# Delta rule: one block for decay, inverse and U/W, with only the transposed inverse updated by products

## The diff under test

Four things are done. Decay, inverse and U/W become one block, in which the first level is made beside the decay matrices. `XI` is no longer updated by a product: after each update of `XT`, TensorE turns it and ScalarE copies the result to `XI`. GpSimd does the scaling of V and K between its masked blocks. The two gate products over 8 columns become one over 40 padded columns. `XT` moves to the gate rows' memory; the level masks are loaded one block earlier, and the gate rows during the scan.

```diff
@@ gates
-                for g in range(2):
-                    x = slice(8 * g, 8 * g + 8)
-                    for k in range(KD):
-                        mm = split_matmul(pe, bank[6 + g][0:8, :], (wgh[:, k, x], wg[:, k, x]), (hT[:, k, :], catT[:, k, :]), k == 0, k == KD - 1)
+                for k in range(KD):
+                    mm = split_matmul(pe, bank[6][0:GP, :], (wgh[:, k, :], wgl[:, k, :]), (hT[:, k, :], catT[:, k, :]), k == 0, k == KD - 1)
...
@@ second products and the new turn
-                        if l < LEVELS - 1:
-                            pe.matmul(of_pair(quad(4 + 2 * (m % 2))[:, h, :], l, d), XT[:, g, hs], of_pair(T1[:, g, hs], l, d), start=True, stop=True)
-                        mm = pe.matmul(of_pair(quad(5 + 2 * (m % 2))[:, h, :], l, 1 - d), T1[:, g, hs], of_pair(XT[:, g, hs], l, 1 - d), start=True, stop=True)
+                        mm = pe.matmul(of_pair(quad(4 + m % 2)[:, h, :], l, side), T1[:, g, hs], of_pair(XT[:, g, hs], l, side), start=True, stop=True)
...
+                def turn_back(m):
+                    pe.wait_ge(s_up, m + 1)
+                    if m < 2:
+                        pe.wait_ge(*((s_dt, 8), (s_x0, 8))[m])
+                    else:
+                        pe.wait_ge(s_xi, m - 1)
+                    for h in range(4):
+                        mm = pe.transpose(quad(6 + m % 2)[:, h, :], XT[:, group(m % 8), h * P:h * P + P], ident)
+                    mm.then_inc(s_r, 1)
...
@@ TensorE's order in the merged block (N_UP = 48, N_BACK = 40, AHEAD = 5)
+                for p in range(8):
+                    decay(p)
+                    if p % 2 == 0:
+                        keys(p // 2)
+                    if p >= 2:
+                        first_turn(p - 2)
+                first_turn(6)
+                for j in range(3):
+                    first(j)
+                first_turn(7)
+                for j in range(3, AHEAD):
+                    first(j)
+                for m in range(N_UP):
+                    second(m)
+                    if 1 <= m <= N_BACK:
+                        turn_back(m - 1)
+                    if m + AHEAD < N_UP:
+                        first(m + AHEAD)
+                    if m >= N_BACK + 2:
+                        u_and_w(m - N_BACK - 2)
+                u_and_w(6)
+                u_and_w(7)
...
@@ ScalarE
+                def inverse(m):
+                    act.wait_ge(s_r, m + 1)
+                    act.activation(XI[:, group(m % 8), :], bank[6 + m % 2][:, :], ACT.Copy).then_inc(s_xi, 1)
...
@@ VectorE
+                for p in range(8):
+                    g = group(p)
+                    dve.wait_ge(s_dt, p + 1)
+                    dve.wait_ge(s_pa, p // 2 + 1)
+                    dve.tensor_tensor(AT[:, g, :], bank[2 + p // 2 % 2][:, :], DT[:, p % 2, :], ALU.mult).then_inc(s_am, 1)
+                    dve.wait_ge(s_pq, p // 2 + 1)
+                    dve.tensor_tensor(QA[:, g, :], bank[4 + p // 2 % 2][:, :], DT[:, p % 2, :], ALU.mult).then_inc(s_qm, 1)
+                    if p:
+                        first_xt(p - 1)
...
+                for m in range(N_UP):
+                    l, g = m // 8 + 1, group(m % 8)
+                    dve.wait_ge(s_b, m + 1)
+                    x = of_pair(XT[:, g, :], l, 1 - g // 4)
+                    dve.tensor_tensor(x, x, of_pair(bank[4 + m % 2][:, :], l, 1 - g // 4), ALU.subtract).then_inc(s_up, 1)
+                    if m % 2 and m + 8 < N_UP:
+                        level_block(dve, m + 8).then_inc(s_btd, 1)
+                    if m >= N_BACK + 3:
+                        w_copy(m - N_BACK - 3)
...
@@ GpSimd (masked blocks of level 0, then of the levels with side work between)
+                for p in range(8):
+                    pool.wait_ge(s_am, p + 1)
+                    if p >= 4:
+                        pool.wait_ge(s_xt0, p - 3)
+                    masked(pool, 0, p, p % 4).then_inc(s_bt0, 1)
+                for j in range(0, N_UP, 2):
+                    level_block(pool, j).then_inc(s_bt, 1)
...
+                    if 4 <= j < 44:
+                        side_work(j // 2 - 2)
```

More of the change, by code:

```diff
@@ L591, in build @@
         graw = catT[0:16, 4:8, :]
-        wgh = small[:, 256:384].rearrange("p (k n) -> p k n", k=KD)
+        GP = 40
+        wgl, wgh = (cut(a, KD, GP) for a in (8192, 8192 + KD * GP))
+        s_wgz = sem("gate_w_padded")
         s_wi = s_wi0
@@ L636, in _ @@
                 pool.tensor_scalar(RQ2, RQ2, 1.0 / P, None, ALU.mult).then_inc(s_rl, 1)
+                pool.wait_ge(s_pj, made[WCH - 3])
+                pool.memset(rounded(wgh).bitcast(F32), 0.0)
+                pool.memset(rounded(wgl).bitcast(F32), 0.0).then_inc(s_wgz, 1)
             @block.tensor
@@ L712, in split @@
                         act.wait_ge(s_wg, 16)
-                        high(act, wgh, wg[:, :, :]).then_inc(s_ih, 1)
+                        act.wait_ge(s_wgz, 1)
+                        for g in range(2):
+                            ins = high(act, wgh[:, :, 32 * g:32 * g + 8], wg[:, :, 8 * g:8 * g + 8])
+                        ins.then_inc(s_ih, 1)
                 def conv_silu(q):
@@ L737, in split @@
                         dve.wait_ge(s_ih, p + 1)
-                        v, hi = (WR[p % NWR], WRH[p % NWR]) if p < WCH else (wg[:, :, :], wgh)
-                        low(dve, v, hi).then_inc(s_il, 1)
+                    if p < WCH:
+                        low(dve, WR[p % NWR], WRH[p % NWR]).then_inc(s_il, 1)
+                    elif p == WCH:
+                        for g in range(2):
+                            hi = wgh[:, :, 32 * g:32 * g + 8]
+                            ins = dve.tensor_tensor(rounded(wgl[:, :, 32 * g:32 * g + 8]), wg[:, :, 8 * g:8 * g + 8], rounded(hi).bitcast(F32), ALU.subtract)
+                        ins.then_inc(s_il, 1)
                 def convolve_pair(q):
@@ L931, in build @@
         KT, VT = cut(0, T, 512), cut(2048, T, 512)
+        LMT = cut(4096, 2, LEVELS, P)
+        s_lm = sem("dn_level_masks")
         s_gt, s_gcp, s_cs, s_m, s_ln, s_bi, s_ex, s_kv, s_kva, s_kvv = (sem(f"dn_cols_{x}") for x in
@@ L937, in _ @@
             def _(sp):
-                sp.wait_ge(s_g_out, 32 * ada_gates_made(len(GROUPS) - 1))
-                for n, (l, j, v) in enumerate(((0, 0, 0), (0, 1, 0), (1, 0, 0), (1, 1, 0), (0, 0, 1), (0, 1, 1))):
-                    sp.dma_start(G[:, n, :], gate_dram[l, j, v:v + 1, :].to_broadcast([P, D])).then_inc(s_g_in, 16)
+                sp.dma_start(LMT, t["levels"]).then_inc(s_lm, 16)
             @block.tensor
@@ L1011, in build @@
         DT = cut(12288, 2, 512)
[L1012 to L1063, removed]
@@ L1069, in build @@
-        XI, XT = cut(8192, 8, 512), cut(16480, 8, 512)
-        T1 = hT[:, :, :]
[L1071 to L1126, removed]
-                        if l < LEVELS - 1:
-                            pe.matmul(of_pair(quad(4 + 2 * (m % 2))[:, h, :], l, d), XT[:, g, hs], of_pair(T1[:, g, hs], l, d), start=True, stop=True)
-                        mm = pe.matmul(of_pair(quad(5 + 2 * (m % 2))[:, h, :], l, 1 - d), T1[:, g, hs], of_pair(XT[:, g, hs], l, 1 - d), start=True, stop=True)
[L1130 to L1133, removed]
-                for l in range(1, LEVELS):
-                    for g in range(8 + 3):
-                        if g < 8:
-                            second(l, g)
-                        if g >= 3 and l + 1 < LEVELS:
-                            first(l + 1, g - 3)
-            @block.scalar
-            def _(act):
-                for n in range(8, 8 * LEVELS):
-                    act.wait_ge(s_a, n + 1)
-                    act.activation(T1[:, n % 8, :], bank[n % 4][:, :], ACT.Copy).then_inc(s_t1, 1)
-            @block.vector
-            def _(dve):
-                def odd_blocks(l, groups):
-                    for g in groups if l < LEVELS else ():
-                        level_block(dve, 8 * l + g).then_inc(s_btd, 1)
-                for g in range(8):
-                    dve.wait_ge(s_bt, g + 1)
-                    dve.tensor_tensor(heads(XT[:, g, :], 4), ident.rearrange("p (a c) -> p a c", a=1).to_broadcast([P, 4, P]),
-                                      heads(BT[:, g % 4, :], 4), ALU.subtract).then_inc(s_xt0, 1)
-                    dve.wait_ge(s_a, g + 1)
-                    dve.tensor_tensor(heads(XI[:, g, :], 4), ident.rearrange("p (a c) -> p a c", a=1).to_broadcast([P, 4, P]),
-                                      quad(g % 4), ALU.subtract).then_inc(s_x0, 1)
-                odd_blocks(1, (1, 3, 5, 7))
-                for m in range(8 * (LEVELS - 1)):
-                    l, g = m // 8 + 1, m % 8
-                    dve.wait_ge(s_b, m + 1)
-                    if l < LEVELS - 1:
-                        x = of_pair(XI[:, g, :], l, g // 4)
-                        dve.tensor_tensor(x, x, of_pair(bank[4 + 2 * (m % 2)][:, :], l, g // 4), ALU.subtract)
-                    x = of_pair(XT[:, g, :], l, 1 - g // 4)
```

(231 more changed lines are left out.)

3 lines of the change are left out of this document (1 added, 2 removed).

## The program it belongs to

```python
decay = exp(where(incl, gc[:, None] - gc[None, :], -inf))
a_low = where(strict, (k * beta) @ k.T * decay, 0)
sol = triangular_solve(a_low + I, concat([v * beta, k * beta * exp(gc)]))   # u, w
attn = (q @ k.T) * decay
# then a scan over the chunks with u, w, attn
```

## Baseline

| | |
|---|---|
| median of 3 runs | 2246.08 us (2243.09 to 2248.1) |
| profiled execution | 2245.01 us, span 2243.2 us |
| TensorE (PE) busy | 2073.1 us, 92% |
| VectorE (DVE) busy | 1433.0 us, 64% |
| ScalarE (ACT) busy | 1123.7 us, 50% |
| GpSimd (POOL) busy | 209.0 us, 9% |
| mean granted TensorE clock | 0.964 |

### Profiler output for the unedited kernel

The page is one execution under the profiler, slowest core; times in us unless marked ns, Lnnn a source line. Parts: engine busy times, 40 slices in busy tenths (PEclk is TensorE's granted clock), DMA queues, the critical chain, the costliest instruction groups (busy, mean ns, idle before and its releaser), DMA issues. The chain is left out here.

```text
span 2243.2 us, 27424 instructions
## 1 busy us (share of the span) xinstructions
PE 2073.1 (92%) x10862; PEld 1695.9 (76%) x10862; DVE 1433.0 (64%) x1421; ACT 1123.7 (50%) x1258; POOL 209.0 (9%) x222
## 2 busy tenths in 40 slices
PE   3999988997899999989977899999999999999994
PEld 2667558997688888878666688888788878888883
DVE  3552276346632232356866688888889888888884
ACT  3221253211532232253435577777778777777773
POOL 0101013224100000014321000000000000000001
PEclk8999999999899999999997999999999999999997
DMA  8667312000257332323004899999999999999993
GB/s 313 236 246 295 131 49 69 1 1 35 79 168 243 106 103 75 113 77 95 1 18 171 295 376 372 370 377 377 367 374 375 382 364 375 375 382 367 379 367 143
DMA packets 246375, 507.14 MB, mean 226 GB/s; under 512 B 11998, under 2 KB 80791, under 8 KB 239847
## 3 DMA queue, kind: packets, MB, share of 16 engines
q1 hardware_dynamic: 242791, 491.17, 60.7%
q0 software_dynamic: 3456, 14.16, 1.7%
HBM read 485.34 MB, written 19.96 MB: 225 GB/s over the span
## 5 line engine op out<-in xcount | busy, mean ns | idle before, releaser
L136 DVE TENSOR_TENSOR arena_r<-arena,arena_r 128x2048 fp32r<-128x2048 f32 (+2 forms) x456 | 928.3, 2049 | 341.4 <-ACT arena_r L132 340.6
L132 ACT ACTIVATE arena_r<-arena 128x2048 fp32r<-128x2048 f32 (+2 forms) x456 | 779.0, 1722 | 320.9 <-DMA arena<-in_moe_w 236.4
L2475 PE MATMUL bank<-arena_r,gate_rows_r 128*128 128x512 f32 x896 | 350.7, 391 | 0.0
L141 PE MATMUL bank<-hT_r,arena_r 128*128 128x512 f32 (+1 forms) x688 | 262.7, 382 | 15.7 <-DVE arena_r L136 13.1
L2473 PE MATMUL bank<-arena_r,arena_r 128*128 128x512 f32 x672 | 267.0, 397 | 0.0
L2474 PE MATMUL bank<-arena_r,arena_r 128*128 128x512 f32 x672 | 261.5, 389 | 0.0
L142 PE MATMUL bank<-catT_r,arena_r 128*128 128x512 f32 (+1 forms) x688 | 260.2, 378 | 0.0
L143 PE MATMUL bank<-hT_r,arena_r 128*128 128x512 f32 (+1 forms) x688 | 260.1, 378 | 0.0
L2475 PEld LDWEIGHTS bank<-arena_r,gate_rows_r 128*128 128x128 f32 x896 | 169.0, 189 | 36.3
L2504 PE MATMUL bank<-arena_r,hT_r 128*128 128x512 f32 x448 | 177.9, 397 | 9.7 <-DVE catT_r L2597 9.2
L2505 PE MATMUL bank<-arena_r,hT_r 128*128 128x512 f32 x448 | 174.7, 390 | 0.0
(11 more groups left out here) (404 smaller groups left out, 2976.1 us busy)
## 6 DMA issues: line engine op xcount, KB each, us to landing
arena<-in_moe_w SPq DMA_DIRECT2D x336, 1024.0 KB, 6.0
gate_rows<-in_ada_w SPq DMA_DIRECT2D x40, 1024.0 KB, 7.6
arena<-in_ffn_w SPq DMA_DIRECT2D x44, 512.0 KB, 5.3
arena<-in_ev_w_in SPq DMA_DIRECT2D x14, 1024.0 KB, 5.4
arena<-in_ffn_w SPq DMA_DIRECT2D x11, 1024.0 KB, 4.8
arena<-in_od_w_in SPq DMA_DIRECT2D x9, 1024.0 KB, 5.3
arena<-in_ada_w SPq DMA_DIRECT2D x8, 1024.0 KB, 17.4
expert_rows_in<-ada_bias_rows SPq DMA_DIRECT2D x8, 1024.0 KB, 7.3
```

The costliest lines, as they stand in the source:

```text
L132: return act.activation(rounded(hi), v, ACT.Copy)
L136: return dve.tensor_tensor(rounded(v), v, rounded(hi).bitcast(F32), ALU.subtract)
L141: pe.matmul(acc, xh_, wh_, start=start, stop=False)
L2475: mm = pe.matmul(out_bank, lo, wh[:, k, :], start=False, stop=(kk == KD - 1))
```

## On the chip

Change in run time: -1.4%.

| | before | after |
|---|---|---|
| median beside each other | 2246.66 us (4 runs) | 2214.52 us (4 runs, 2210.87 to 2215.45) |
| span of the profiled execution | 2243.2 us | 2212.4 us |
| TensorE (PE) busy | 2073.1 us | 2040.8 us |
| VectorE (DVE) busy | 1433.0 us | 1413.0 us |
| ScalarE (ACT) busy | 1123.7 us | 1152.1 us |

The ratio is 0.9859, with a 95% interval of 0.9844 to 0.9874: 32.1 us faster. ScalarE's extra 28 us are 48 copies of 0.60 us, one behind each group's four turns.

The account below looks back on a forecast made before the run. TensorE, back to back in the inverse, was taken as the limit. The merged block was to save 35 us and the gate product 5.6 us, together 40 us: 2206 us, range 2195 to 2219.

Parts of the forecast that it names:

- The main cause: Inverse: TensorE back to back, 20 instructions a step for 24, 2.24 us for 2.68, in 40 steps.
- The rest of the block: Decay, inverse and U/W merged into one block: 144 us instead of 178.7, 35 us less.
- the front: Merged block until the first second product: 29 us, with decay and keys 16.4 us and a drain of some 7 us.
- The turns and masks: Start of the merged block: they run beside decay and keys, which stay at 16.4 us as before.
- the drain: Merged block, between decay and keys and the first second product: some 7 us.
- What follows the front: Merged block: 90 us for 40 full steps, 24 us for the last level with U/W, 1 us of copies.
- The clock as the way to slower: Merged block: TensorE's new waits lower its clock, 114 us of products become about 200, kernel near 2290 us; chance 2%.
- GpSimd as the milder way to slower: Inverse: GpSimd's side work in 20 pairs of steps makes each pair wait 1 us, kernel 2226 us.
- The gate product: Ahead of the attention: 24 matmuls remain of 48, so 5.6 us go, on the path.

Follow-up runs that it names:

- the delta block alone: The changed kernel with the two gate products of before put back: 2223.37 us, ratio 0.9899 to the kernel before.

## Looking back

### Why the prediction was right, and where it was off

The prediction was 2206 us with a range of 2195 to 2219, faster with 0.97. The kernel took 2214.52 us against 2246.66. Direction and range hold. The gain was forecast as 40 us and was 32.1 us, and 28.8 and 33.2 us when the changed kernel was measured twice more beside the kernel before.

**The main cause holds: TensorE's instruction count.** The prediction said that in the inverse TensorE is back to back, so a step of 20 instructions replaces one of 24, 2.24 us for 2.68. The step measured 2.18 us. With the product for XI put back in the otherwise changed kernel, the step was 2.68 us again and the kernel took 2235.8 us, against 2216.0 us for the changed kernel beside it. From the first second product to the scan this run needed 132.50 us and the changed kernel 112.36 us: 20.1 us, 40 steps of 0.50 us. TensorE was busy for 70.00 of 70 us in both. That is the largest piece of the gain.

**The rest of the block.** Decay, inverse and U/W were to take 144 us instead of 178.7. They took 147.6 us in two traces of the changed kernel and 145.1 us in a third, against 179.7 and 177.6 us before, a gain of 30 to 35 us. Of it, 3.0 to 3.4 us are left behind the first second product beside the shorter step; there U/W now stands between the last products and a block end is gone. The other 7 to 11 us lie ahead of it, where level 0 now stands beside the decay matrices and another block end is gone. No run takes these apart.

**The term that was too small: the front.** The prediction counted 29 us until the first second product; it was 35.2 us in two traces and 32.7 us in a third. The parts that it names, 16.4 us of decay and keys and a drain of some 7 us, add up to 23.4 us; it does not say what the other 5.6 us are. Both named parts were longer.

- The turns and masks were to run beside the decay matrices. But the turns stand between the decay groups in TensorE's order and wait there for VectorE's first XT, by 0.94, 0.71 and 0.52 us in three rows. The last decay group's products begin 20.35 us after the decay's first matmul, and 15.34 us before the change: 5.0 us more.
- Behind that, the drain took 13.8 us, and 11.3 us in the third trace (an estimate: the front less 16.4 and 5.0 us). TensorE stands idle for up to 2.49 us between short bursts there, and then a stretch runs at the lower level of its granted clock, 1.2 GHz (0.50 in the window from 364 to 368 us of the first trace, 1.00 in the third): 16 first-product instructions took 3.78 us, and 2.05 us in the other execution of the same kernel. The two fronts are 2.5 us apart by it.

VectorE's first XT took 1.38 us, and 0.68 us when VectorE made the masked blocks of level 0 itself. It had waited for GpSimd's masked block, which ended 0.55 us before it. The Trainium skill ("SBUF — State Buffer", section "Terms") says of the port pair that VectorE and GpSimd share that it is exclusive for a whole instruction and the loser "fully blocks". The trace agrees: 1.38 us against 0.68 us. That this wait lengthened the front is not shown: with the masked blocks on VectorE the front took 32.24 us, against 32.71 us in the unaltered kernel's third trace.

What follows the front was counted as 115 us and took 112.4 us, so 2.6 us of the error were made up by luck of sign.

**The clock as the way to slower.** The prediction feared the lower level for the whole merged block. It came for a few us in the drain. It can also come at the scan's start: from the scan's memset to GpSimd's next instruction 39.3 or 40.9 us pass. Both values occurred in the kernel before and in the changed one, so this is no cost of the change. From the first second product to the scan the changed kernel took 112.36 us in each trace.

**GpSimd as the milder way to slower.** The prediction feared that GpSimd's side work would make TensorE wait 1 us in each pair of steps. It did not: TensorE was busy for 70.00 of 70 us in the inverse, and GpSimd idled 2.08 us before a masked block of the later levels.

**The gate product.** Its 5.6 us were nearly right for its place: with two gate products put back, 12.62 us passed from the first of them to the attention, and 7.23 us with one, 5.4 us less.

**What the sum left out: a lead need not reach the end whole.** The prediction added up what each stage saves and took the remaining 1,700 us as fixed. In the traces the gate product and the block together gave 37.3 us in the mean, 3 us less than forecast; the block's front is what was missing. Three traces of the changed kernel lead the two of before by 34 to 42 us at the start of the expert layer's weight stream, 36.9 us in the mean. At the end the same traces are 33.2 us apart in the mean, and the medians of the three comparisons 29 to 33 us. So of the 8 us that are missing about 3 go to the block and 4 or more to the stream. The stream runs with full DMA engines at 369 to 373 GB/s. It took 1006.4 and 1010.3 us in two traces of the kernel before, 1010.5, 1016.1 and 1009.5 us in three of the changed kernel. The clearest case is the gate product put alone into the kernel before: it led by 8.0 us at the stream's start, and the kernel took 2248.5 us against 2246.2, no gain at all. With the delta block alone the kernel took 2223.4 us, with both 2212.8 us, against 2246.0 us before. So the two parts add up at the stream's start, 7.8 and 30.1 us against 36.9 us for both, and not at the end, where they are worth -2.3 and 22.7 us against 33.2 us for both.

**What stays open.** Part of this is scatter: the unaltered changed kernel's stream varied by 6.6 us over three traces. But the ten runs with the gate product alone have a median from which a stream of about 1017 us follows, if all of them reached it when the traced one did (an estimate: 2248.5 less 1229.3 and less the 1.8 us between time and span). The same estimate gives 1007 us for the kernel before beside it. The traces come from several chips: the changed kernel's second and third were taken on other chips than the second of the kernel before, and for the first of each the record names no chip. So a difference between chips is not ruled out for the traced streams; the times set beside each other in these later comparisons are from one chip each. Why a kernel whose stream code is unaltered streams slower was not found.

### What to carry to other kernels

Where TensorE is back to back with products this narrow, 64 or 128 columns, count instructions, not columns: replacing eight product instructions by four turns won half a microsecond in each of 40 steps. The turn brings a copy on ScalarE and a longer chain, and TensorE still did not wait, with eight independent groups to choose from. It is no rule for wide products: the gate matmuls, over 512 columns, are 0.23 us apart. Before stages are put side by side, follow the engine that serves both: the turns between the decay groups stretched those by 5.0 us, a VectorE operation doubled beside a GpSimd one, and the idle gaps while the pipeline fills were followed by the lower clock. A gain ahead of a long stage with full DMA engines should get a wider range than its own rows suggest, since that stage varies by more than small gains are worth; check the lead at its start and again at its end.

### What the runs showed of the hardware

- In float32 a second product over 64 columns cost about as much per instruction as a first product over 128: in the changed kernel 8 instructions of either kind, back to back, took 0.85 and 0.89 us. A turn of 128 by 128 is one instruction, 0.11 us, and a product of that size two.
- The same kernel's front varied by 2.5 us and its scan by 1.6 us from one execution to the next, by where the lower clock level fell (granted clock 0.50 and 1.00 in the same 4 us of the front).
- A VectorE operation with two inputs in SBUF took 1.38 us beside a GpSimd masked block and 0.68 us without one, and the profile shows the wait as busy time.
- A weight stream with the same code varied between 1006.4 and 1016.6 us over the traces of all kernels run here, at a granted clock of 1.00 and at 373 to 369 GB/s in the two windows shown.
